# Attention with each head's keys on 64 rows and its values on 64 columns of TensorE, the two heads' products in turn

## The edit

The zero padding goes: the scores of a head multiply 64 rows of queries and keys, and the values of a head are the 64 columns of `v_rows` themselves, with the result on the head's 64 partitions. The groups of a pair are put in another order and taken together as (0, 1), (2) and (3, 4), so that the products of head 0 and head 1 alternate one by one; scores of the two heads go to different banks, and those of 384 and 512 keys are cut into pieces of at most 256 columns, those of 256 keys into pieces of 128. Scores are now formed at the steps 0, 2 and 3 of a pair, products with values at the steps 4, 5 and 7. The scores wait for the maximum of the group right before their step, where they waited for the one before that. The transposed probabilities have two buffers.

The diff, without the hunk of semaphore names:

```diff
@@ -70,7 +70,8 @@
-GROUPS = (((0, 3),), ((0, 2), (0, 0)), ((0, 1), (1, 1)), ((1, 2), (1, 0)), ((1, 3),))
+GROUPS = (((0, 3),), ((1, 3),), ((0, 1), (1, 1)), ((0, 2), (0, 0)), ((1, 2), (1, 0)))
+TOGETHER = ((0, 1), (2,), (3, 4))
 PER_ATT = len(GROUPS)
@@ -237,14 +238,15 @@
-        def keys_of(jp):
...
-            return raw[:, 5, :].rearrange("p (h n) -> p h n", h=2) if jp % 2 == 0 else kT[:, :, :]
...
-        def values_of(jp):
...
-            home = igate_decay if jp == NPAIR - 1 else macc
-            return home[:, :, :].rearrange("p a n -> p (a n)").rearrange("p (t q d) -> p t q d", t=NT, d=DH)
+        def score_home(g, h=0):
...
+            return ps[:, (4, 5, 4 + h, 4, 5)[g % PER_ATT], :]
...
+        def probsT_of(g):
...
+            if g % 2 == 0:
+                return probsT[:, :]
+            return igate_decay[:, 0, :] if g // PER_ATT == NPAIR - 1 else macc[:, 1, :]
@@ -741,9 +743,9 @@
                 act.wait_ge(S["probsT_ps"], g + 1)
-                if g >= 1:
-                    act.wait_ge(S["out_ps"], g)
-                act.activation(probsT[:, :], ps[:, 6, :], ACT.Copy).then_inc(S["probsT_done"], 1)
+                if g >= 2:
+                    act.wait_ge(S["out_ps"], g - 1)
+                act.activation(probsT_of(g), ps[:, 6, :], ACT.Copy).then_inc(S["probsT_done"], 1)
@@ -781,10 +783,7 @@
-                        act.wait_ge(S["w_used"], b)
-                        act.activation(keys_of(j)[0:DH, 0, :], ps[0:DH, (b - 1) % 2, :], ACT.Copy)
-                        act.activation(keys_of(j)[DH:P, 1, :], ps[DH:P, (b - 1) % 2, :], ACT.Copy)\
-                           .then_inc(S["taken"], 1)
+                        take(b - 1, kT[:, j % 2, :], ACT.Copy)
                     if r == UU:
@@ -1110,22 +1109,38 @@
-            def scores(g):
-                if not 0 <= g < N_GROUPS:
+            def together(jp, which):
...
+                rows = [[(PER_ATT * jp + n, i, at, w) for n in TOGETHER[which]
+                         for hh, i, at, w in parts(n) if hh == h] for h in range(2)]
+                return [(h, *x) for pair in zip(*rows) for h, x in enumerate(pair)]
...
+            def key_pieces(jp, which):
...
+                for (h0, *a), (h1, *b) in zip(together(jp, which)[0::2], together(jp, which)[1::2]):
+                    w = a[-1]
+                    piece = 2 * P if w > 2 * P else P
+                    for k0 in range(0, w, piece):
+                        for h, (g, i, at, _) in ((h0, a), (h1, b)):
+                            yield h, g, i, at, k0, min(w, k0 + piece)
...
+            def scores(step):
+                jp, r = divmod(step, PER_ATT)
+                which = [groups[0] for groups in TOGETHER].index(r) if r in (0, 2, 3) else None
+                if which is None or not 0 <= jp < NPAIR:
                     return
-                jp = g // PER_ATT
-                if g == 0:
+                if r == 0:
...
+                    pe.wait_ge(S["taken"], pair_block(jp, QQ) + 1)
+                if step == 0:
                     pe.wait_ge(S["taken"], 8)
-                    pe.wait_ge(S["keys_zero"], 4)
-                if g % PER_ATT == 0:
...
-                    pe.wait_ge(S["taken"], pair_block(jp, QQ) + 1)
-                if g >= 2:
-                    pe.wait_ge(S["biased"], g - 1)
-                for h, i, at, w in parts(g):
-                    mm = pe.matmul(ps[:, 4 + g % 2, at:at + w], qT[:, jp % 2, i * P:(i + 1) * P],
-                                   keys_of(jp)[:, h, 0:w], start=True, stop=True)
-                mm.then_inc(S["scores_ps"], 1)
+                else:
+                    pe.wait_ge(S["biased"], step)
+                for h, g, i, at, k0, k1 in key_pieces(jp, which):
+                    rows, home = slice(h * DH, (h + 1) * DH), 0 if which == 1 else at
+                    mm = pe.matmul(score_home(g, h)[:, home + k0:home + k1], qT[rows, jp % 2, i * P:(i + 1) * P],
+                                   kT[rows, jp % 2, k0:k1], start=True, stop=True)
+                mm.then_inc(S["scores_ps"], len(TOGETHER[which]))
@@ -1138,23 +1153,23 @@
-            def times_v(g):
-                if not 0 <= g < N_GROUPS:
+            def times_v(last):
+                jp, r = divmod(last, PER_ATT)
+                which = [groups[-1] for groups in TOGETHER].index(r) if r in (1, 2, 4) else None
+                if which is None or not 0 <= jp < NPAIR:
                     return
-                jp = g // PER_ATT
-                pe.wait_ge(S["probsT_done"], g + 1)
-                if g % PER_ATT == 0:
-                    pe.wait_ge(S["values"], jp + 1)
-                    if jp > 0:
-                        pe.wait_ge(S["a_ready"], jp)
-                for h, i, at, w in parts(g):
-                    for kt in range(i + 1):
-                        mm = pe.matmul(ps[:, 7, i * P:(i + 1) * P],
-                                       values_of(jp)[:, kt, 2 * h:2 * h + 2, :].rearrange("p q d -> p (q d)"),
-                                       probsT[:, at + kt * P:at + (kt + 1) * P],
-                                       start=(g % PER_ATT == 0 and kt == 0),
-                                       stop=(g % PER_ATT == PER_ATT - 1 and kt == i))
-                mm.then_inc(S["out_ps"], 1)
+                pe.wait_ge(S["probsT_done"], last + 1)
+                if which == 0 and jp > 0:
+                    pe.wait_ge(S["a_ready"], jp)
+                seqs = [[(g, i, at, kt) for hh, g, i, at, w in together(jp, which) if hh == h for kt in range(i + 1)]
+                        for h in range(2)]
+                for pair in zip(*seqs):
+                    for h, (g, i, at, kt) in enumerate(pair):
+                        c0 = (2 * jp + h) * DH
+                        mm = pe.matmul(ps[h * DH:(h + 1) * DH, 7, i * P:(i + 1) * P], v_rows[:, kt, c0:c0 + DH],
+                                       probsT_of(g)[:, at + kt * P:at + (kt + 1) * P],
+                                       start=(kt == 0), stop=(kt == i))
+                mm.then_inc(S["out_ps"], len(TOGETHER[which]))
@@ -1458,10 +1473,6 @@
             dve.memset(wx_diag[:, :, :], 0.0).then_inc(S["consts_dve"], 1)
-            for jp in range(2):
-                dve.memset(keys_of(jp)[DH:P, 0, :], 0.0).then_inc(S["keys_zero"], 1)
-                dve.memset(keys_of(jp)[0:DH, 1, :], 0.0).then_inc(S["keys_zero"], 1)
-            dve.memset(values_of(0)[:, :, 1:3, :], 0.0)
             dve.wait_ge(S["relb_in"], 16)
@@ -1550,7 +1561,7 @@
                     return
-                jp, dst, sc = g // PER_ATT, probs_of(g), ps[:, 4 + g % 2, :]
+                jp, dst, sc = g // PER_ATT, probs_of(g), score_home(g)
                 stats = att[:, g % 3, :]
@@ -1560,7 +1571,7 @@
                     link(dve.scalar_tensor_tensor(out=dst.rearrange("p (h n) -> p h n", h=2),
-                                                  in0=sc.rearrange("p (h n) -> p h n", h=2), scalar=DH ** -0.5,
+                                                  in0=ps[:, 4:6, 0:2 * P], scalar=DH ** -0.5,
                                                   in1=bias[:, 2 * jp:2 * jp + 2, 2 * P - 1::-1],
@@ -1595,17 +1606,6 @@
-            def pad_values(jp):
...
-                dst = values_of(jp)
-                if jp == NPAIR - 1:
-                    dve.memset(dst[:, :, 1:3, :], 0.0)
-                elif jp > 0:
-                    dve.wait_ge(S["out_ps"], PER_ATT * jp)
-                dve.tensor_copy(dst[:, :, 0:4:3, :],
-                                v_rows[:, :, 2 * jp * DH:2 * (jp + 1) * DH].rearrange("p t (h d) -> p t h d", h=2))\
-                   .then_inc(S["values"], 1)
...
             def a_out_lo(jp):
@@ -1677,7 +1677,6 @@
                             a_out_lo(j - 2)
-                        pad_values(j - 1)
                     if j > 0:
@@ -1728,8 +1727,6 @@
                             b_out(NPAIR - 1)
-                        if r == 2:
-                            pad_values(NPAIR - 1)
                         if r in (3, 7):
...
                         for step in gate_steps(r):
```

More of the change, by code:

```diff
@@ L286, in build @@
             "decay_done mult_in mult_done u_done c_mid b_mid ch bh c_ready b_ready mix_ps "
-            "keys_zero values scores_ps biased exped normed probsT_ps probsT_done out_ps a_hi a_ready "
+            "scores_ps biased exped normed probsT_ps probsT_done out_ps a_hi a_ready "
             "gate_ready wb_taken macc_done mg_hi_done mg_done x_again x2_ps x2_done x2g_done x2_sq x2_stat x2_rstd xn2_done "
```

## What the kernel has to compute

```python
A_HEADS, A_HEAD_DIM, CHUNK, A_LEFT_CHUNKS, REL_CLIP = 8, 64, 64, 8, 128
def chunked_rel_attention(q, k, v, rel_bias):
    ...
    scores = jnp.einsum('bcqhd,bckhd->bhcqk', q, k_band).astype(jnp.float32) * (A_HEAD_DIM ** -0.5)
    ...
    scores = jnp.where(valid[None, None, :, None, :], scores + bias[None, :, None], -1e30)
    probs = jax.nn.softmax(scores, axis=-1).astype(v.dtype)
    out = jnp.einsum('bhcqk,bckhd->bcqhd', probs, v_band)
    return out.reshape(b, s, A_WIDTH)

def hybrid_mixer(xn, w_in, ...):
    proj = xn @ w_in
    ...
    merged = (gates[:, :, 0] * (a_out @ w_branch[0])
              + gates[:, :, 1] * (b_out @ w_branch[1])
              + gates[:, :, 2] * (c_out @ w_branch[2]))
    return merged @ w_out
```

## The kernel as it stood

| | |
|---|---|
| median of 3 runs | 802.94 us (802.44 to 803.74) |
| the profiled execution | 805.84 us, of which the span is 804.1 us |
| granted clock of TensorE, mean | 0.995 |
| PE busy | 779.1 us (97%) |
| PEld busy | 636.5 us (79%) |
| DVE busy | 500.4 us (62%) |
| ACT busy | 453.9 us (56%) |
| POOL busy | 208.3 us (26%) |
| chain that ended last | PE 78%, DVE 10%, ACT 6% |

### Its profile

One profiled execution on the slowest core, in us unless ns is written; L12 is line 12 of the kernel. 1 busy time (PEld: TensorE's weight loads), 2 busy tenths in 40 slices (PEclk: granted clock), 3 DMA queues, 4 the chain that ended last, 5 costly groups with the idle time before them and its releaser, 6 DMA issues.

```text
span 804.1 us, 10810 instructions
## 1 busy us (share of the span) xinstructions
PE 779.1 (97%) x3691; PEld 636.5 (79%) x3691; DVE 500.4 (62%) x712; ACT 453.9 (56%) x594; POOL 208.3 (26%) x124
## 2 busy tenths in 40 slices
PE   7999999999999999999999999999999999999994
PEld 5787878888788888888888788877778787877882
DVE  6704576476654202222022569999999888888887
ACT  5244666565553322223221556888888788787762
POOL 3654433233233343444442532000000000000033
PEclk9999999999999999999999999999999999999998
DMA  9569999782121263233228538999999999989964
GB/s 315 158 220 378 373 343 365 270 301 79 53 79 53 79 209 105 87 97 105 92 91 265 186 131 322 408 409 408 409 410 410 409 409 409 409 315 338 378 217 189
DMA packets 134317, 206.73 MB, mean 257 GB/s; under 512 B 10813, under 2 KB 65669, under 8 KB 134278
## 3 DMA queue, kind: packets, MB, share of 16 engines
q1 hardware_dynamic: 126084, 188.80, 64.4%
q10 hardware_dynamic: 5890, 9.04, 3.1%
q0 software_dynamic: 2304, 8.39, 2.8%
HBM read 157.95 MB, written 48.25 MB: 256 GB/s over the span
## 4 chain that ended last, share of the span: by engine, by line
PE 78%; DVE 10%; ACT 6%; issue 3%; ACTq 3%; POOL 1%; DMA 0%; DVEq 0%; POOLq 0%
PE ps L1048 23%; PE ps L1050 22%; PE ps L1049 22%; DVE w_lo L387 3%; PE ps L1322 2%; ACT w_hi L376 1%; PE ps L1126 1%; PE ps L1152 1%; PE ps L1275 1%; PE ps L1329 1%; PE ps L1249 1%; ACT xn L942 1%; ACTq L878 1%; PE ps L1137 1%; PE ps L1439 1%
## 5 line engine op out<-in xcount | busy, mean ns | idle before, releaser
L381 POOL TENSOR_TENSOR w_lo<-raw,w_hi 128x1024 fp32r<-128x1024 f32 x72 | 174.4, 2425 | 260.0 <-ACT w_hi L369 260.0
L369 ACT ACTIVATE w_hi<-raw 128x1024 fp32r<-128x1024 f32 x73 | 76.7, 1056 | 183.8 <-PE ps L1050 156.6
L1048 PE MATMUL ps<-xn_hi,w_hi 128*128 128x512 f32 x352 | 141.8, 403 | 0.0
L1050 PE MATMUL ps<-xn_hi,w_lo 128*128 128x512 f32 x352 | 137.2, 390 | 0.0
L1049 PE MATMUL ps<-xn_lo,w_hi 128*128 128x512 f32 x352 | 137.0, 389 | 0.0
L1048 PE MATMUL ps<-w_hi,xT_hi 128*128 128x512 f32 (+1 forms) x248 | 98.6, 398 | 4.9 <-DVE w_lo L387 4.8
L1050 PE MATMUL ps<-w_hi,xT_lo 128*128 128x512 f32 (+1 forms) x248 | 95.6, 385 | 0.0
L1049 PE MATMUL ps<-w_lo,xT_hi 128*128 128x512 f32 (+1 forms) x248 | 95.5, 385 | 0.0
L654 POOL DMA_INDIRECT raw_mg<-slots,slot_idx x7 | 7.4, 1054 | 287.0 <-DMA slots<-y_tile 285.2
L1049 PEld LDWEIGHTS ps<-xn_lo,w_hi 128*128 128x128 f32 x352 | 66.2, 188 | 15.1 <-issue 1.9
L1048 PEld LDWEIGHTS ps<-xn_hi,w_hi 128*128 128x128 f32 x352 | 66.1, 188 | 14.8 <-issue 1.9
(11 more groups left out here) (320 smaller groups left out, 1504.5 us busy)
## 6 DMA issues: line engine op xcount, KB each, us to landing
slots<-raw SPq DMA_DIRECT2D x65, 512.0 KB, 6.9
raw<-in_w_in SPq DMA_DIRECT2D x52, 512.0 KB, 4.2
raw_mg<-in_exp_w_down SPq DMA_DIRECT2D x35, 512.0 KB, 11.1
raw<-in_exp_w_gate SPq DMA_DIRECT2D x29, 512.0 KB, 10.8
raw_a<-in_exp_w_gate SPq DMA_DIRECT2D x26, 512.0 KB, 10.5
raw_c<-in_exp_w_up SPq DMA_DIRECT2D x24, 512.0 KB, 11.8
raw_mg<-in_exp_w_up SPq DMA_DIRECT2D x22, 512.0 KB, 11.8
raw<-in_exp_w_up SPq DMA_DIRECT2D x15, 512.0 KB, 11.8
```

The source lines that it names most:

```text
L369: nc.scalar.activation(w_hi[:, b % HI_SLOTS, :], raw_buf(b), ACT.Copy)\
L381: eng.tensor_tensor(w_lo[:, b % HI_SLOTS, :], raw_buf(b), w_hi[:, b % HI_SLOTS, :].bitcast(F32), ALU.subtract)\
L1048: pe.matmul(dst, hi_l, hi_r, start=start, stop=False)
L1050: return pe.matmul(dst, lo_l, hi_r, start=False, stop=stop)
```

## Forecast, written ahead of the run

TensorE was taken to bound the attention stage; about 14 us off its products and 5 us of new waits gave 803 - 14 + 5 = 794 us. It predicted 793.5 us, between 786 and 804 us.

## On the chip

The kernel now needs 0.75% less time.

The changed kernel takes 797.11 us (796.43 to 798.8) against 802.9 us (802.44 to 803.74): ratio 0.9925, interval 0.9906 to 0.9945, so 4.4 to 7.5 us less. Its profiled execution took 796.77 us, with a span of 795.0 us.

What follows compares the result with a forecast made beforehand.

Steps and rivals of the forecast that it cites:

- TensorE bounds the stage: Attention stage, 150 to 191 us: TensorE busy all 41.00 us, so time off its products shortens the end, unless VectorE or ScalarE arrive last.
- 35 us of products with the values and of scores fall to 17.6 us: TensorE's attention products, 20 groups: head 0 and head 1 halves of the array run side by side, 35 to 17.6 us.
- 3.5 us are given back: In each of 24 stretches of products, first and last instruction lack a partner, at 0.11 to 0.21 us: some 3.5 us.
- 5 us of new waits for VectorE: Scores of a pair's first step wait for VectorE: about 1.5 us in two pairs, perhaps 2.5 us in the last.
- 2.2 us: At the scores of a pair's first step: how much earlier the faster products bring TensorE there since the step at 150.5 us.
- The sum: Whole kernel: 803 - 14 + 5 = 794 us; the 14 us is the products' saving less what is given back.
- Slower, at 806 us, should the halves run one after the other: Rival: array or weight loads shared, more smaller pieces, new waits stay; about 806 us; slower by over 0.2% given 0.15.

## Looking back

### Why the prediction was right, and which terms were off

The main cause of the gain: products of two heads, each on half of the array, run on TensorE at the same time. In the changed kernel two such products start 0.01 us apart, and the pair's pass takes the 0.11 us that one product's pass took alone before. With all products of one head put ahead of those of the other, and all else as changed, the time was 802.63 us, where the changed kernel took 797.11 us and the kernel before 802.9 us and, measured beside that run, 803.47 us. Its shorter stretches and part of its longer ones still overlapped: in the profiled executions 4.06 us of the loss are in the attention's stretch (from the first gate product to the first transpose after the mixer), where 6.84 us had been won, and another 2.9 us lie behind it, where TensorE's instructions are the same.

Point by point:

- *TensorE bounds the stage, so its time comes off the end.* Right. TensorE's time for everything between the products of the large projections, waits included, fell by 7.2 us (55.3 to 48.1 us) and the attention's stretch by 6.84 us. The medians fell by 5.8 us, with 4.4 to 7.5 us as the interval.
- *35 us of products with the values and of scores fall to 17.6 us by running side by side.* (20 times 1.75 us is 35.0 us, and half of it 17.5 us.) Right in kind; this was an assumption without a row, and the trace bears it out: the two heads' products start 0.01 us apart. The Trainium skill ("TensorE: Matmul & The Clock Gate", Part 3) says that such products run concurrently; for two halves in float32 this trace agrees.
- *3.5 us are given back, because the first and the last product of each stretch have no partner.* The wrong reason, and too small: every product has a partner. What is given back is a price for each change between products of different shapes (full array, 64 columns, 64 rows): the first weights of the new shape were loaded together with their product, 0.35 us after the load ahead had ended, where weights of the same shape were loaded 0.22 us ahead. A pair has 12 such changes, all four have 48. Without its waits, TensorE's time between the large products fell from 54.6 to 45.4 us, by 9.2 us instead of 17.6 us: 8.4 us are given back instead of 3.5 us. With six more changes in a step and the same work, the step took 0.90 us longer, 0.15 us a change; 48 of them make 7.2 us of the 8.4 us, and the other 1.2 us are not traced.
- *5 us of new waits for VectorE, 1.5 us at each of two pairs and 2.5 us at the last.* (These add up to 5.5 us.) The place and the mechanism were right, the size was not: 0.7 us at one pair, none at another, 1.95 us at the last, where 0.7 us had been idle before, so 1.95 us more in all. TensorE came only 0.8 us earlier to the scores (26.15 us after the start of the QQ step, the wait left out, instead of 26.94 us), not 2.2 us, because of the changes of shape, of which some ten lie in between. When two VectorE operations were moved behind that step of the last pair, its idle time fell from 1.95 to 0.69 us and the stretch by 1.19 us.
- *The sum.* 17.6 - 3.5 - 5 gave 9.1 us and a forecast of 793.5 us; measured in the trace, 17.6 - 8.4 - 2.0 gives 7.2 us. Two wrong sizes partly cancelled: what is given back was forecast 4.9 us too small, the new waits 3.0 us too large. That the total came near is in part luck, and in part one thing, since a smaller win on the products left less to wait for.
- *Slower, at 806 us, should the halves run one after the other.* They did not. What it would have cost no run shows, since even with the heads apart part of the products overlapped. An estimate from the trace: TensorE's 45.4 us without waits, with the 17.6 us of overlap taken back, are 63 us against 54.6 us before, so some 8 us over the time before, or 811 us; the 806 us lacked the changes of shape.

The Trainium skill ("TensorEngine Tiling (Array Packing)", Tiling Modes) says that a change of the tiling mode drains TensorE. The trace agrees: the weights of a new shape were not loaded ahead, and each change cost 0.14 to 0.16 us here.

Open: whether the 1 us between the stretch's 6.84 us and the median's 5.8 us is anything but scatter; the part behind the stretch alone took 354.8 to 357.7 us in six profiled executions with the same 1661 instructions of TensorE there.

### What to carry to other kernels

A product that fills half of the array, padded with zeros or alone, took the time of a full one here. Two products on different rows or different columns streamed together where they stood close to each other in the program (in turn, or with two products of one head ahead of two of the other). Count the changes of shape (0.15 us each here) as well as the columns, and group products by shape, but leave something for TensorE to do where another engine arrives last. Where TensorE gets faster, look for the engine whose result it needs first: two VectorE operations moved behind such a place gave another 1.19 us of the stretch.

### What the hardware showed that was not expected

- TensorE did not hold to program order between halves of the array. With four products of one head ahead of four of the other, the other head's first pass started at 148.74 us, ahead of three passes of the first head (148.84, 148.95 and 149.06 us) that stand before it. With two products for each head, order made no difference (0.66 us for eight records with the values and 1.14 us for eight of scores, as with the heads in turn). The Trainium skill ("TensorE: Matmul & The Clock Gate", Part 3) says that matmuls start and end strictly in program order; the starts in this trace differ, and the trace decides.
- A half-array pass without a partner had the same slot as a full one, 0.11 us for 128 streamed columns: with 64 columns of weights in the four passes that streamed alone, with 64 rows in the twelve records of scores that took 1.68 us with the heads apart instead of 1.15 us in turn.
- After 1.63 and 0.42 us of idleness, with 1.2 us of products between them, the granted clock of TensorE was 0.52 for about 3 us, close to the lower of its two levels (1.2 GHz), and eight records of scores took 2.08 us instead of 1.14 us. With 0.95 and 1.00 us of idleness at the same place, in the changed kernel, the clock stayed at 1.00. Each was seen in one profiled execution.
